# Order of adaLN's gate blocks and timing of the first row loads in a hybrid pooling and linear-attention layer

## The chip, the cores and the metric

The program runs on all 8 NeuronCores of one Trainium2 chip; core b computes sequence b of the batch, and the cores exchange nothing. The metric is the device time of one execution in microseconds, that of the slowest core. The engines of a core are called PE (TensorE), ACT (ScalarE), DVE (VectorE), POOL (GpSimd) and SP (SyncE, which here only issues DMAs).

## The reference, cut to what matters

Each sequence has 4096 tokens of width 1024.

```
mod = silu(c) @ w_ada + b_ada;  shift, scale, gate = split(mod, 3)
h = rmsnorm(x, g_norm) * (1 + scale) + shift
pv, pg, q, k, v, gg, a_low, mg_pool, mg_gla = split(h @ w_in)
pooled = trailing-window mean of pv (windows 2, 4, 8, 16) - pv
y_pool = (pooled @ w_pool_group per group) * pool_scale * silu(pg)
o = chunked gated linear attention(q, k, v, decay from a_low), rmsnorm per head
y_gla = o * silu(gg)
merged = sigmoid(mg_pool) * (y_pool @ w_pool_out) + sigmoid(mg_gla) * (y_gla @ w_gla_out)
y = rmsnorm(x + gate * (merged @ w_out), g_final)
```

The vector `gate` depends on c only. The kernel computes it once, as two products with the last 1024 columns of `w_ada` (blocks `ga0` and `ga1`), spreads it over all partitions in `gate_bc`, and multiplies the two blocks of `w_out` by it (stage `wog`), so that the last product already carries the gate.

## The kernel before, in words

**Turns and stages.** The tokens go through in four turns (p = 0 to 3) of 1024, as two halves of 512. A turn has a front (`al`, `up`, `v`, then `q` and `k`), a middle (`gg`, `pv` with `pg`, `mgp`, `wpo`, `mgg`, 16 products each) and a back (`wgo`, 16 products, and `wo`, 16 products, the latter running on into the front of the next turn). A product is eight matmuls of 128x128 by 128x512 into one PSUM bank. Between the products of the middle stand the small steps of eight attention chunks (`kt`, `sc`, `o`, `d`, `st`, `nrm`, `ot`), and the preparation of the next turn's x: `xs` (ACT squares a tile of x, line 487; POOL takes the root, lines 804 and 806) and `xm` (DVE scales the tile, line 623), for tile s at the middle's places 54 + 5s and 56 + 5s, where `mgp` starts at 48, `wpo` at 64 and `mgg` at 80. In the back, `xb` transposes these tiles.

**One order for all engines.** `all_stages` writes one list of keys (stage, turn, index), and each engine walks it in this order and does its part of every key; nothing overtakes on an engine. Waits are on counted semaphores. PE takes the PSUM bank that has been unused longest (`plan_banks`: four banks during the middle, eight from `wgo` on until the next `gg`) and waits until its reader is through: ACT empties `mgp` and `mgg` (lines 560 and 565), DVE empties `wpo` (line 712), `ga` (line 673), `wgo` (line 747) and, for `ot`, multiplies (line 740). DVE's line 734 is `nrm`, which scales a chunk's output before `ot` transposes it; its factors come from ACT's squares (line 578) over POOL.

**Weights.** The blocks of weights (1024 x 512, 2 MB of float32 in HBM, 1 MB of bf16 in SBUF) rotate through five slots in the order of `blocks_of(p)`. Block n goes into slot n mod 5, and is asked for when the last product of block n - 5 is done (`LAST`, `after`). Nearly all are casting DMAs issued by POOL (line 771); some of the later turns are copies issued by SP. The `wog` scalings of `wo0` stand at `mgg` 8 to 15 on DVE (line 752), those of `wo1` at `wgo` 0 to 7. In turn 0 the order ends with

```
... mgp0 mgp1 wpo0 wpo1 ga0 ga1 mgg0 mgg1 wgo0 wgo1 wo0 wo1
```

and both `ga` products stand behind `wpo` 15.

**SP's queue.** SP walks the same list. It loads the x tiles of the next turn (`load_x`, line 873: tiles 0 and 1 at `yp` 15, tile s + 2 once `xm` of tile s is done) and the rows of x that are added at the end (`load_row`, line 870), rows of 128 tokens (512 KB) into the five buffers `yo`. The first five are asked for together at `ga` 1, once the semaphores show that the earlier contents of these buffers (`ps_bc`, `wg`, `bg_bc`) have been used. SP also stores the folded and the scaled weights (lines 887 and 909), and the outputs (line 916).

Of the kernel before, what the change touches and what calls it, by code (L numbers as in the profile page):

```python
# [17 lines left out]
NYO = 5  # L18
# [16 lines left out]

def blocks_of(p):
    first = ["v0", "v1", "q", "k"] + (["gg0", "wpt0", "gg1", "wpt1"] if p == 0 else ["gg0", "gg1"])
    pool = ["pg0", "pg1"] if p == 0 else ["pv0", "pg0", "pv1", "pg1"]
    return first + pool + ["mgp0", "mgp1", "wpo0", "wpo1"] + (["ga0", "ga1"] if p == 0 else []) + ["mgg0", "mgg1", "wgo0", "wgo1", "wo0", "wo1"]


def front(p):
# [18 lines left out]
def middle(p):  # L61

    dense = []
    for i in range(16):
        dense.append([("gg", p, i)])
        if p == 0:
            dense[-1].append(("fold", 0, i))
    for j in range(8):
        dense += [[("hin", p, 2 * j), ("pv", p, 2 * j)], [("pv", p, 2 * j + 1)],
                  [("pg", p, 2 * j), ("win", p, 2 * j), ("hin", p, 2 * j + 1)],  # L70
                  [("pg", p, 2 * j + 1), ("win", p, 2 * j + 1), ("yp", p, 2 * j), ("yp", p, 2 * j + 1)]]
    for st in ("mgp", "wpo", "mgg"):
        dense += [[(st, p, i)] for i in range(16)]
        if st == "wpo" and p == 0:
            dense[-1] += [("ga", 0, 0), ("ga", 0, 1)]
        elif st == "mgg" and p == 0:
            for k in range(8):
                dense[8 - 16 + k].append(("wog", 0, k))
    at = {}
    for c in range(8):  # L80
        b = 8 + 11 * c
        at.setdefault(b, []).extend([("kt", p, c), ("sc", p, c)])
        at.setdefault(b + 2, []).extend([("o", p, c), ("d", p, c), ("st", p, c)])
        at.setdefault(b + 5, []).append(("nrm", p, c))
        at.setdefault(b + 8, []).append(("ot", p, c))
    if p + 1 < NP:
        for s in range(8):
            at.setdefault(54 + 5 * s, []).append(("xs", p + 1, s))
            at.setdefault(56 + 5 * s, []).append(("xm", p + 1, s))
    out = []  # L90
    for i, g in enumerate(dense):
        out += at.get(i, []) + g
    return out
# [19 lines left out]
def all_stages():  # L113
    out = []
    for a in range(2):
        for s in range(4):
            out += [("xs", 0, 4 * a + s), ("xm", 0, 4 * a + s)]
        out += [("xb", 0, 4 * a + i) for i in range(4)]
    for j in range(8):
        out += [("ada", 0, j), ("mod", 0, j)]  # L120
    rest = []
    for p in range(NP):
        f, qk = front(p)
        for n, g in enumerate(f):
            if n and rest:
                out += rest.pop(0)
            out += g
        out += qk + middle(p) + back(p)
        rest = [g for s in range(4, 8) for g in rows_out(p, s)] + [[("fs", p, 7), ("fy", p, 6)], [("fy", p, 7)]]
    for g in rest:  # L130
        out += g
    return out
# [23 lines left out]
def build_nc():  # L156
# [21 lines left out]
    bank, before = plan_banks(order)  # L178

    seq = [(p, b) for p in range(NP) for b in blocks_of(p)]  # L180
    num = {pb: n for n, pb in enumerate(seq)}
    loads = {}
# [17 lines left out]
    with ExitStack() as es:  # L200
# [89 lines left out]
        S = {n: es.enter_context(nc.semaphore(n)) for n in names}  # L290
# [15 lines left out]
        def n_of(key):  # L306

            return (16 if key[0] in ("win", "hin", "yp", "wog") else PER.get(key[0], 8)) * key[1] + key[2] + 1

        def row_use(m):  # L310

            return (m % NYO, m // NYO + 1) if m < 8 * NP - 5 else (NYO + m - 8 * NP + 5, 1)
# [551 lines left out]
        @block.sync  # L864
        def _(sp):
            def load_row(m):
                b, u = row_use(m)
                if u > 1:
                    sp.wait_ge(y_st[b], 16 * (u - 1))
                sp.dma_start(out=rows[m], in_=x_d[m * 128:(m + 1) * 128, :]).then_inc(r_in[b], 16)  # L870

            def load_x(p, s):
                sp.dma_start(out=xt[s % 2] if p else x0[s], in_=x_d[p * 1024 + s * 128:p * 1024 + (s + 1) * 128, :]).then_inc(x_in[s], 16)

            sp.dma_start(out=cols[:, :], in_=cols_d).then_inc(S["cols_in"], 16)
            for s in range(8):
                load_x(0, s)
            sp.dma_start(out=ps_bc[:, :], in_=ps_d.partition_broadcast(128)).then_inc(S["bc_in"], 16)
            sp.dma_start(out=gh_bc[:, :], in_=gh_d.partition_broadcast(128)).then_inc(S["bc_in"], 16)
            sp.dma_start(out=bg_bc[:, :], in_=bgate_d.partition_broadcast(128)).then_inc(S["bc_in"], 16)  # L880
            sp.dma_start(out=gfin_bc[:, :], in_=gfin_d.partition_broadcast(128)).then_inc(S["bc_in"], 16)
            for key in order:
                st, p, i = key
                n = n_of(key)
                if st == "fold" and i % 8 == 7:
                    sp.wait_ge(S["fold_sb"], n)
                    sp.dma_start(out=scr[i // 8], in_=fold[i // 8].rearrange("p k n -> p (k n)")).then_inc(fold_out[i // 8], 16)
                elif st == "yp" and i == 15 and p + 1 < NP:
                    sp.wait_ge(S["yp"], n)
                    sp.wait_ge(S["h_in"], n)  # L890
                    sp.wait_ge(S["h_out"], 8 * p + 8)
                    load_x(p + 1, 0)
                    load_x(p + 1, 1)
                elif st == "yp" and i == 15:
                    sp.wait_ge(S["yp"], n)
                    sp.wait_ge(S["h_in"], n)
                    sp.wait_ge(S["h_out"], 8 * p + 8)
                    sp.wait_ge(S["l_out"], 6 * p + 6)
                    for m in range(8 * NP - 5, 8 * NP):
                        load_row(m)  # L900
                elif st == "ga" and i == 1:
                    sp.wait_ge(S["fold_sb"], 16)
                    sp.wait_ge(S["ga_sb"], 2)
                    for m in range(NYO):
                        load_row(m)
                elif st == "wog" and i % 8 == 7:
                    cb = i // 8
                    sp.wait_ge(S["wog"], n)
                    sp.dma_start(out=scr[2 + cb], in_=slots[num[(0, f"wo{cb}")] % NSLOT][:, :, :].rearrange("p k n -> p (k n)")).then_inc(wo_out[cb], 16)
                elif st == "xm" and p and i + 2 < 8:  # L910
                    sp.wait_ge(S["x_xn"], n)
                    load_x(p, i + 2)
                elif st == "fy":
                    b, u = row_use(n - 1)
                    sp.wait_ge(S["f_y"], n)
                    sp.dma_start(out=y_out[(n - 1) * 128:n * 128, :], in_=rows[n - 1]).then_inc(y_st[b], 16)
                    if NYO <= n + 3 < 8 * NP - 5:
                        load_row(n + 3)
                for nx in after.get(key, ()):
                    if loads[nx][0] == "copy":  # L920
                        sp.wait_ge(S[st + "_ps"], n)
                        c = COPIES.index(nx[1])
                        if nx[0] == 1:
                            sp.wait_ge((fold_out + wo_out)[c], 16)
                        if key in (("wo", 0, 14), ("wo", 0, 15)):
                            sp.wait_ge(wo_out[i % 2], 16)
                        sp.dma_start(out=slots[num[nx] % NSLOT][:, :, :].rearrange("p k n -> p (k n)"), in_=scr[c]).then_inc(slot_in["copy", num[nx] % NSLOT], 16)
            for m in range(8 * NP - 5 - NYO, 8 * NP):
                b, u = row_use(m)
                sp.wait_ge(y_st[b], 16 * u)  # L930
# [45 lines left out]
```

## Time and profile before

| | before |
|---|---|
| time, median of 3 runs | 1340.04 us (1305.15 to 1470.41) |
| time of the profiled execution | 1303.74 us |
| its span on the slowest core (6) | 1302.1 us; the cores 1294.1 to 1302.1 |
| mean granted clock of PE, cores | 0.979 to 0.993 |
| PE busy | 1218.7 us, 94% of the span |
| DVE, ACT, POOL busy | 47%, 38%, 27% |
| chain that ended last | PE 90%, DMA 7% |
| DMA | 148.47 MB, mean 114 GB/s |

The span runs from the first to the last instruction of a core; the profiled execution's own time is 1.64 us longer. Busy shares are means over stages with different limits, so a stretch of the timeline says more than they do. The granted clock is PE's, as a share of 2.4 GHz. For a DMA the profile gives the time at which it was issued and how long it took to land.

### The profile page before, as it was taken

What the parts mean: (1) busy time and instruction counts of PE and PEld (TensorE: products, weight loads), DVE (VectorE), ACT (ScalarE), POOL (GpSimd) and SP (SyncE); (2) the same over time, 40 slices, a digit from 0 to 9 for tenths busy, and PEclk for the clock granted to TensorE, in tenths of its full rate; (3) what the DMA queues carried; (4) which work ended last, traced back from release to release, by engine and by line L of the source; (5) the groups of instructions that cost most, each with busy time, mean ns of one, the idle gap of its engine ahead of it and who ended that gap; (6) DMA issues with size and microseconds to landing.
All of it is one profiled execution on the core that took longest, in us unless ns stands there. A gap on an engine that the chain in (4) does not pass through costs nothing.

```text
span 1302.1 us, 21954 instructions; the slowest of 8 cores (1294.1 to 1302.1 us)
## 1 busy us (share of the span) xinstructions
PE 1218.7 (94%) x6456; PEld 600.5 (46%) x6576; DVE 607.9 (47%) x992; ACT 501.0 (38%) x1062; POOL 355.3 (27%) x534
## 2 busy tenths in 40 slices
PE   1399999995999999999999999999999999999997
PEld 1244554542444445555444445454544444545443
DVE  2244467351656325544457315735356424635235
ACT  4153354523125345453215444553414534452302
POOL 6000144210432015521342004621242103531043
PEclk9599999998999999999999999999999999999999
DMA  9984551558347833364227922375216941383103
GB/s 216 168 144 93 106 106 36 142 119 191 98 98 188 216 63 61 58 161 114 65 68 188 230 65 47 63 162 152 65 39 173 226 92 39 66 171 73 65 1 130
DMA packets 29504, 148.47 MB, mean 114 GB/s; under 512 B 4368, under 2 KB 4560, under 8 KB 18384
## 3 DMA queue, kind: packets, MB, share of 16 engines
q0 software_dynamic: 12544, 78.22, 35.1%
q1 hardware_dynamic: 16848, 68.84, 15.4%
q8 instruction: 60, 0.98, 0.3%
q14 instruction: 52, 0.43, 0.1%
HBM read 204.29 MB, written 20.97 MB: 173 GB/s over the span
## 4 chain that ended last, share of the span: by engine, by line
PE 90%; DMA 7%; issue 1%; POOL 1%; DVE 1%; SPq 0%; ACT 0%; POOLq 0%; DVEq 0%; ACTq 0%
PE ps L351 65%; PE ps L398 9%; PE ps L439 8%; DMA slot<-w_blocks 3%; DMA rw<-x 3%; PE ps L474 1%; PE ps L461 1%; PE ps L468 1%; PE ps L462 1%; DMA rv<-x 1%; PE ps L367 1%; POOL t L849 1%; PE ps L391 1%; PE ps L416 1%; PE ps L451 1%
## 5 line engine op out<-in xcount | busy, mean ns | idle before, releaser
L351 PE MATMUL ps<-hT,slot 128*128 128x512 bf16 x2872 | 643.9, 379 | 4.0 <-issue 0.2
L351 PEld LDWEIGHTS ps<-hT,slot 128*128 128x128 bf16 x2944 | 286.0, 98 | 328.9 <-issue 2.7
L771 POOL DMA_DIRECT2D slot<-w_blocks x70 | 43.2, 618 | 420.3 <-PE ps L351 284.9
L439 PE MATMUL ps<-slot,t 128*128 128x512 bf16 x500 | 119.0, 379 | 4.0 <-POOL t L849 3.4
L398 PE MATMUL ps<-slot,hT 128*128 128x512 bf16 x500 | 117.3, 383 | 4.2 <-DMA slot<-w_blocks 3.6
L351 PE MATMUL ps<-sgg,slot 128*128 128x512 bf16 x501 | 116.4, 379 | 0.6
L351 PE MATMUL ps<-yp,slot 128*128 128x512 bf16 x500 | 111.2, 379 | 0.6
L849 POOL TENSOR_TENSOR t<-t,tmp 128x512 bf16<-128x512 bf16 x64 | 76.5, 1196 | 100.6 <-DVE tmp L747 100.6
L659 DVE TENSOR_TENSOR rqk<-ps,rw 128x512 bf16<-128x512 f32 x64 | 44.3, 692 | 95.0 <-PE ps L351 58.0
L591 ACT ACTIVATE junkf<-yo 128x1024 bf16<-128x1024 f32 x27 | 28.4, 1052 | 141.4 <-DVE yo L759 141.4
L726 DVE SCALAR_TENSOR_TENSOR G_f<-G_f,decay,ps 128x256 f32<-128x256 f32 x128 | 52.9, 475 | 61.3 <-PE ps L468 61.2
L398 PEld LDWEIGHTS ps<-slot,hT 128*128 128x128 bf16 x512 | 49.8, 98 | 66.6 <-issue 8.8
L439 PEld LDWEIGHTS ps<-slot,t 128*128 128x128 bf16 x512 | 49.8, 98 | 64.9 <-issue 5.7
L747 DVE TENSOR_TENSOR tmp<-ps,yp 128x512 f32<-128x512 f32 x64 | 44.2, 691 | 70.0 <-PE ps L351 63.6
L837 POOL TENSOR_TENSOR yp<-rw 128x512 bf16<-128x512 f32 x64 | 73.6, 1165 | 11.0 <-ACT rw L551 11.0
L351 PEld LDWEIGHTS ps<-yp,slot 128*128 128x128 bf16 x512 | 49.8, 98 | 56.8
L351 PEld LDWEIGHTS ps<-sgg,slot 128*128 128x128 bf16 x512 | 49.2, 98 | 55.4
L717 DVE TENSOR_TENSOR scs<-ps,trimask 128x512 bf16<-128x512 f32 x32 | 22.0, 689 | 111.0 <-PE ps L451 111.0
L712 DVE TENSOR_TENSOR t<-ps,t 128x512 bf16<-128x512 f32 x64 | 44.2, 690 | 48.0 <-PE ps L351 48.0
L583 ACT ACTIVATE S_bf<-G_f,decay 128x256 bf16<-128x256 f32 x128 | 54.5, 496 | 28.9 <-DVE G_f L726 28.9
L565 ACT ACTIVATE yp<-ps 128x512 bf16<-128x512 f32 x64 | 37.3, 594 | 72.9 <-PE ps L351 72.6
L759 DVE TENSOR_TENSOR yo<-ps,yo 128x512 f32<-128x512 f32 x54 | 37.3, 690 | 51.7 <-PE ps L439 42.4
(122 smaller groups left out, 1303.0 us busy)
## 6 DMA issues: line engine op xcount, KB each, us to landing
slot<-w_blocks POOLq DMA_DIRECT2D x70, 1024.0 KB, 11.3
rw<-x SPq DMA_DIRECT2D x29, 512.0 KB, 6.4
yo<-x SPq DMA_DIRECT2D x27, 512.0 KB, 10.7
y<-yo SPq DMA_DIRECT2D x27, 512.0 KB, 5.2
slot<-wscr SPq DMA_DIRECT2D x12, 1024.0 KB, 5.0
y<-rw SPq DMA_DIRECT2D x5, 512.0 KB, 2.6
rv<-x SPq DMA_DIRECT2D x4, 512.0 KB, 11.1
sgg<-w_ada POOLq DMA_DIRECT2D x4, 512.0 KB, 30.5
```

Source lines behind the costliest of these rows:

```text
L351: m = pe.matmul(bk(key), lhsT=slot[:, k, j * 128:(j + 1) * 128], rhs=rhs3[:, k, :], start=(k == 0), stop=(k == 7))
L398: m = pe.matmul(bk(key), lhsT=hT[s // 4][:, k, (s % 4) * 128:(s % 4 + 1) * 128], rhs=sl[:, k, :], start=(k == 0), stop=(k == 7))
L439: m = pe.matmul(bk(key), lhsT=t1[s // 4][:, k, (s % 4) * 128:(s % 4 + 1) * 128], rhs=sl[:, k, :], start=(k == 0), stop=(k == 7))
L565: act.activation(out=ypool[a][:, j, :], in_=bk(key), func=AF.Sigmoid).then_inc(S["mgg_sb"], 1)
L583: m = act.activation(out=S_bf[:, h, :], in_=G_f[:, h, :], func=AF.Copy, scale=decay[:, p % 2, h, i:i + 1])
L659: dve.tensor_tensor(out=(qd if st == "q" else kinv)[:, i, :], in0=bk(key), in1=edge[m % 4], op=ALU.mult).then_inc(S[st + "_sb"], 1)
L712: dve.tensor_tensor(out=t1[a][:, j, :], in0=bk(key), in1=t1[a][:, j, :], op=ALU.mult).then_inc(S["wpo_sb"], 1)
L726: m = dve.scalar_tensor_tensor(out=G_f[:, h, :], in0=G_f[:, h, :], scalar=decay[:, pp % 2, h, pi:pi + 1], in1=pD[:, h * 256:(h + 1) * 256] ...
L747: dve.tensor_tensor(out=tmp[q % 3][:, :], in0=bk(key), in1=ypool[a][:, j, :], op=ALU.mult).then_inc(S["wgo_sb"], 1)
L771: pool.dma_start(out=slots[num[(p, b)] % NSLOT][:, :, :].rearrange("p k n -> p (k n)"), in_=wb_d[WROW[b]]).then_inc(slot_in["cast", num[(p ...
L837: pool.tensor_tensor(out=ypool[a][:, j, :], in0=pl[i % 3], in1=spg[i % 4], op=ALU.mult).then_inc(S["yp"], 1)
L849: pool.tensor_tensor(out=t1[a][:, j, :], in0=t1[a][:, j, :], in1=tmp[tmp_no[key] % 3][:, :], op=ALU.add).then_inc(S["mrg"], 1)
```

## The change

In turn 0 the slot order is changed so that `ga0` stands between `mgp0` and `mgp1`, and `ga1` between `wpo0` and `wpo1`. The two products move accordingly, to behind `mgp` 7 and behind `wpo` 7. SP no longer asks for rows 0 to 4 together at `ga` 1, but for one each at `mgg` 0, 3, 6, 9 and 12 of turn 0, each after that product is done. The other turns keep their order. The kernel's work and its number of DMAs are the same.

```diff
 def blocks_of(p):
     first = ["v0", "v1", "q", "k"] + (["gg0", "wpt0", "gg1", "wpt1"] if p == 0 else ["gg0", "gg1"])
-    pool = ["pg0", "pg1"] if p == 0 else ["pv0", "pg0", "pv1", "pg1"]
-    return first + pool + ["mgp0", "mgp1", "wpo0", "wpo1"] + (["ga0", "ga1"] if p == 0 else []) + ["mgg0", "mgg1", "wgo0", "wgo1", "wo0", "wo1"]
+    if p == 0:
+        return first + ["pg0", "pg1", "mgp0", "ga0", "mgp1", "wpo0", "ga1", "wpo1", "mgg0", "mgg1", "wgo0", "wgo1", "wo0", "wo1"]
+    return first + ["pv0", "pg0", "pv1", "pg1", "mgp0", "mgp1", "wpo0", "wpo1", "mgg0", "mgg1", "wgo0", "wgo1", "wo0", "wo1"]
...
         dense += [[(st, p, i)] for i in range(16)]
-        if st == "wpo" and p == 0:
-            dense[-1] += [("ga", 0, 0), ("ga", 0, 1)]
+        if st == "mgp" and p == 0:
+            dense[-9].append(("ga", 0, 0))
+        elif st == "wpo" and p == 0:
+            dense[-9].append(("ga", 0, 1))
...
-                elif st == "ga" and i == 1:
-                    sp.wait_ge(S["fold_sb"], 16)
-                    sp.wait_ge(S["ga_sb"], 2)
-                    for m in range(NYO):
-                        load_row(m)
+                elif st == "mgg" and p == 0 and i % 3 == 0 and i // 3 < NYO:
+                    sp.wait_ge(S["mgg_ps"], n)
+                    if i == 0:
+                        sp.wait_ge(S["fold_sb"], 16)
+                        sp.wait_ge(S["ga_sb"], 2)
+                    load_row(i // 3)
```

## Rows read from the trace of the kernel before

**Rows 1.** The page, 40 equal slices: tenths busy of PE, tenths of clock granted.

```profile
PE   1399999995999999999999999999999999999997
...
PEclk9599999998999999999999999999999999999999
```

**Rows 2.** Timeline of PE, 236 to 352 us: start, us, instructions, idle before.

```profile
265.44 0.61 PE L474 MATMUL ps<-ident,on 128*128 128x128 bf16 x8
...
283.18 3.62 PE L422 MATMUL ps<-slot,tmp 128*128 128x512 bf16 x16
...
300.92 10.52 PE L351 MATMUL ps<-hT,slot 128*128 128x512 bf16 x47
325.45 1.01 PE L474 MATMUL ps<-ident,on 128*128 128x128 bf16 x8 [14.01 <-ACT yp L565]
...
351.09 1.24 PE L439 MATMUL ps<-slot,t 128*128 128x512 bf16 x5 [0.95 <-POOL t L849]
```

**Rows 3.** Timeline of ACT, 236 to 352 us.

```profile
323.57 1.06 ACT L487 ACTIVATE rw<-rw 128x1024 bf16<-128x1024 f32 x1 [17.77 <-DMA rw<-x]
```

**Rows 4.** The chain of waits in order of time, 225 to 355 us: start, us.

```profile
290.34 33.15 DMA rw<-x
```

**Rows 5.** DMA issues, landings: windows from 283, 285.3, 287 (casts) and 287.7 (row 0).

```profile
slot<-w_blocks POOLq DMA_DIRECT2D x1, 1024.0 KB, 10.1
...
slot<-w_blocks POOLq DMA_DIRECT2D x1, 1024.0 KB, 18.4
...
slot<-w_blocks POOLq DMA_DIRECT2D x1, 1024.0 KB, 24.6
...
yo<-x SPq DMA_DIRECT2D x1, 512.0 KB, 14.5
```

**Rows 6.** Timeline of DVE, 236 to 352 us.

```profile
312.13 1.29 DVE L752 TENSOR_TENSOR slot<-slot,gate_bc 128x512 bf16<-128x512 bf16 x2 [9.15 <-DMA slot<-w_blocks]
313.35 1.65 DVE L734 SCALAR_TENSOR_TENSOR on<-ps,rsq,gh_bc 128x256 bf16<-128x256 f32 x4
```

**Rows 7.** DMA issues, landings: windows 159.2 to 159.85 (SP's store), 239 to 241.

```profile
wscr<-t SPq DMA_DIRECT2D x1, 1024.0 KB, 16.2
...
rw<-x SPq DMA_DIRECT2D x1, 512.0 KB, 10.8
```

**Rows 8.** The page, DMA queues: packets, MB, share of sixteen engines' span.

```profile
q0 software_dynamic: 12544, 78.22, 35.1%
q1 hardware_dynamic: 16848, 68.84, 15.4%
```

**Rows 9.** Core 6 in one stretch: us, busy PE PEld DVE ACT POOL, clock, DMA, GB/s.

```profile
320.00:330.00 10.00, 4.54 (x20) 2.34 (x21) 4.11 (x7) 3.59 (x7) 0.74 (x2) 0.57 0.21 84
```

**Rows 10.** The chain of turn 0, right behind the wait and ten us later.

```profile
326.47 4.62 PE ps L351 x16
...
336.71 3.45 PE ps L351 x16
```

**Rows 11.** The chain of turn 1: the same six products, the first `wo`.

```profile
618.48 10.31 PE ps L351 x47
...
652.12 1.89 PE ps L439 x8
```

**Rows 12.** The cores: core 1's span and clock; its longest PE wait, 100 to 400.

```profile
core 1: 1301.3 us, clock 0.980
...
PE ps L474 <- ACT yp L565: 12.3, 1, 12.3
```

**Rows 13.** Timelines of ACT, DVE and SP's queue (tile 6), around `wpo` and `mgg`.

```profile
252.90 1.05 ACT L487 ACTIVATE rw<-rw 128x1024 bf16<-128x1024 f32 x1
...
294.80 1.05 ACT L487 ACTIVATE rw<-rw 128x1024 bf16<-128x1024 f32 x1
...
261.20 1.65 DVE L734 SCALAR_TENSOR_TENSOR on<-ps,rsq,gh_bc 128x256 bf16<-128x256 f32 x4
...
279.07 0.33 SPq L873 DMA_DIRECT2D rw<-x  x1
```

## The prediction

> **What bounds the kernel now.** I read the 40 slices of the page first. TensorE (PE) is busy nine tenths or more in all but four slices: the first two, in which weights and inputs arrive, the last, and the tenth, 293 to 325 us, with five tenths; the granted clock reads 8 in that slice [rows 1]. So PE sets the end, and what lies around the change is worth only what PE loses in that one place. PE's timeline shows a single long wait there, 14.0 us: six products of stage `mgg` end at 311.44, and the transposes of `ot` start at 325.45 [rows 2]. They wait for a PSUM bank that ScalarE (ACT) has to empty. ACT's timeline shows why it didn't: for the 17.77 us up to 323.57, so from 305.80, it stands before its `xs` of turn 1, tile 7, for a DMA [rows 3]. The chain of waits gives that load of x by itself: asked for at 290.34, landed 33.15 us later [rows 4].
>
> The cause of those 33 us is in the issues. The end of `wpo` and the two gate products (`ga`, from 283.18, [rows 2]) free three slots at once, so three casts of weights go into POOL's queue within 4 us; they land after 10.1, 18.4 and 24.6 us. Five row loads of SP then go ahead of the x tile, the first of which lands after 14.5 us [rows 5]. The third cast is `wo0`, which VectorE (DVE) scales during `mgg`: DVE stands 9.15 us for it, and so normalises chunk 7 (line 734) at 313.35 to 315.0 only [rows 6]. This is a second, shorter wait under the first: even with ACT free, `ot` could not start before 315.0, 3.6 us after PE is ready.
>
> **The change, part by part.**
> *Gate products.* Two products of eight matmuls move from behind `wpo` 15 to behind `mgp` 7 and `wpo` 7: 3.6 us before, 3.6 us after, on PE, their sum unchanged. DVE's two adds (line 673, one operation per block) move with them to stretches in which DVE has room. Net 0. What moves really is the list of slots: each block is loaded when the block five places ahead of it is used up. `wpo1` and `mgg0` are now asked for together at `mgp` 7, `mgg1` at `mgp` 15, `wgo0` and `wgo1` together at `wpo` 7, and behind `wpo` 15 stands `wo0` alone. I check each new margin with the landing of a second cast, 18.4 us [rows 5]. The tightest is `wpo1`: asked for near 240, landed by 259, first used at `wpo` 8, about 270. `mgg0` is needed only at 287, `wgo0` at 318. POOL issues as many casts as before, and in its queue none stands behind a wait that comes later than now.
>
> *The rows.* SP no longer sends five at `ga` 1, but one each after `mgg` 0, 3, 6, 9 and 12. Five issues remain, 0.5 us each, on an otherwise idle queue. New waits on SP: the x tile 7 now stands behind row 0 alone, which waits for `mgg` 0 (about 288.5, earlier than the tile itself was sent). Behind the later rows stand only the stores of the scaled `wo0` and `wo1`, due after `mgg` 15. The rows themselves are first used by `wo` at about 336; row 0 has then 45 us.
>
> *The stall.* x tile 7 is sent near 290 as now. PE restarted 1.9 us after the tile let ACT go on (323.57 to 325.45, [rows 2, 3]), so the stall is nil if it lands by 309.5, 19 us after being sent. The near rows for it: 14.5 us for a first row behind three casts [rows 5], 16.2 us for a store of 1 MB by SP behind two casts, twice this tile's bytes [rows 7]. Both are under 19, and in the changed kernel only `wo0` and the rest of `wgo1` are ahead. The far bound is today's 33.2. I take under 16. For the second wait: `wo0` is asked for 3.45 us later than `wpo`'s end now, near 287.3; with the 2.9 us that DVE takes behind its landing (312.13 to 315.0, [rows 6]) it must land by 308.5, so within 21 us. Lone cast 10.1, second of a group 18.4, third 24.6 [rows 5]: it is first or second, so I take nil, with 3.6 us as the other end.
> The traffic has room for it: casts take 35.1% of sixteen engines for 78.22 MB, so 5.8 us a MB or 6.1 for one; SP's 15.4% for 68.84 MB make 1.5 us for a row [rows 8]. Between 270 and 320 the new order has four casts, five rows and three tiles: 24.4 + 12.2 = 37 us of 50, where four casts, five rows and a tile now stand in 33 us and need 33.6.
>
> So 14.0 us go. Beside them the clock: it was at 2.4 GHz before PE fell idle, and the stretch 320 to 330 reads 0.57, that is mostly the lower level of 1.2 [rows 9]. Sixteen matmuls behind the stall took 4.62 us where sixteen take 3.45 [rows 10]: 1.17; the eight transposes before them took 1.01 where eight took 0.61 at 265.44 [rows 2]: 0.40. Together 15.6 us on core 6.
> A check by another view: from the same six products to the first `wo` it is 50.2 us in turn 0 (300.92 to 351.09) and 33.6 in turn 1 (618.48 to 652.12) [rows 2, 11]: 16.5 us, of which some tenths are DVE's scalings, which stay.
> The time is the slowest core's. Core 1 spans 1301.3 and loses only 12.3 us in that wait [rows 12]; with the same 1.6 of clock it ends at 1287.4, core 6 at 1302.1 - 15.6 = 1286.5. Beside the span lie 1303.74 - 1302.1 = 1.6 us. **Sum: 1289.0, 14.7 us or 1.1% under the profiled execution's 1303.74.** What is late next: POOL's merged sums at the first `wo`, for which PE waits 0.95 us already now [rows 2].
> The median of the three runs before is 1340.04, 2.8% above that execution, while the lowest is 1305.15. I reckon against the profiled one; the same sum against the median would be 1325.3.
>
> **Rivals.**
> *A remainder stays* (0.15). The x tile is in time, but `wo0` lands as late as now, or `wo1`, asked for at about 303 and needed by DVE at about 319, lands after 18.4, 2.4 us late. For it: DVE does stand on that load today [rows 6], and rows 0 to 2 now share the engines with it. Against: two casts fewer ahead. 3.6 us, or 3.6 + 2.4 and 1.6 of clock, remain: 1292.6 to 1296.6.
> *Volume, not order, is the cause* (0.05): tile 7 still takes over 30 us, the stall stays, 1300 to 1306. Against it is the sum of 37 us in 50. That the edit does not do what it says belongs here; but slot order and row waits follow from the code, so I give that next to nothing.
> *A new wait in place of the old* (0.06), the one that ends slower. The pair of casts at `mgp` 7 lands on x tile 2, sent at about 242 and needed by ACT's `xs` at 254.6 (252.90 today, [rows 13]); the pair at `wpo` 7 lands on tile 6. ACT in order holds chunk 5's sums, these POOL's power and DVE's line 734 (261.20 today, so 262.9, [rows 13]), and with it the emptying of `wpo`'s banks. Today tile 2 takes 10.8 us behind one cast; a store of 1 MB behind two took 16.2 [rows 7]. At 16.2 ACT is 4 us late, which four banks hide (4 products of 1.72 = 6.9 us). At 33.2, the slowest tile of today, tile 2 lands at 275.8; between the two rows of today lie 8.3 us, the most that the steps between them take, so PE loses up to 275.8 + 8.3 - 262.9 - 6.9 = 14.3. Tile 6, sent at 279.07 today and, the gate products being ahead of it, 3.45 later then, would come at 315.7, where ACT wants it at 294.80 [rows 13]: 20.9 late, less the 5.6 that ACT may be behind before PE stands (305.80 to 311.44), 15.3. Together 29.6 against 15.6 gained: 1318. Each begins to cost at a landing of about 18 us, and the two eat the gain from 27. The two queues visibly share the engines today, as the rows land between the casts [rows 5].
> The Trainium skill ("DMA: Bandwidth & Descriptors", section on queues, rings and completion order) says that each engine takes turns between the queue rows packet by packet. By that rule tile 2 would not wait for both casts, and this rival would vanish; nothing above needs it.
> *More than expected* (0.04): under 1278, for which I see no mechanism; DVE's and POOL's lighter turn might give 1 us.
>
> **The numbers.** Forecast 0.70: 1289, own range 1284 to 1292. Of the remaining chance, 0.15, 0.05, 0.06 and 0.04 as above. The low end, 1282, is the sum less 7 us, half of what it gains, for terms of which no row tells. From there to 1306 all but the fourth and part of the third are held. The three runs shown don't say at which level a time is read, so the upper end is the sum against their median, 1325. By 2%, which is about what a measurement here can tell from no change, faster would need under 1278: 0.05. Slower needs the third rival at more than its worst row: 0.03. Within 2%: 0.92.
>
> **What would show it.** PE's wait at the `ot` transposes (14.0) gone; ACT's wait for x tile 7 gone or under 4 us, and its landing under 19 us; DVE's 9.15 us before the scaling of `wo0` under 3; clock 1.00 in 300 to 330; the distance from the six products to the first `wo` about 34 us. Wrong would be: ACT waiting for x in 250 to 300, PE waiting within `wpo`, or PE waiting for a slot (`wpo1`).

## The result, and the profile after

The changed kernel takes 1290.11 us (median of 4 runs, 1287.79 to 1290.25). Against the kernel before the ratio is 0.9882, 95% interval 0.9858 to 0.9906, and a second comparison (s12 below) gave 0.9881 (0.9866 to 0.9896). Single executions of several kernels here, the one before among them, took 2 to 20% longer than the rest (the longest 1542.66 us, in s1); the ratios and the times given below leave these out. The profiled execution took 1290.11 us, its slowest core (2) spans 1288.6.

The page after, 40 slices. The five in PE's tenth slice and the eight of its clock [rows 1] have become nines:

```profile
PE   0399999999999999999999999999999999999997
...
PEclk9599999999999999999999999999999999999999
```

The timelines of PE, ACT and DVE in the kernel after, core 2 (start, us, instructions, idle before). They answer to [rows 2, 3, 6]. PE goes from the six products to the transposes of `ot` with no wait, ACT squares tile 7 at 306.20 without waiting, and DVE starts on `wo0` at once (no bracket):

```profile
301.64 10.31 PE L354 MATMUL ps<-hT,slot 128*128 128x512 bf16 x47
311.78 0.61 PE L477 MATMUL ps<-ident,on 128*128 128x128 bf16 x8
...
335.83 1.89 PE L442 MATMUL ps<-slot,t 128*128 128x512 bf16 x8 [0.93 <-POOL t L852]
...
263.02 1.06 ACT L490 ACTIVATE rw<-rw 128x1024 bf16<-128x1024 f32 x1 [1.80 <-DMA rw<-x]
...
306.20 1.05 ACT L490 ACTIVATE rw<-rw 128x1024 bf16<-128x1024 f32 x1
...
303.40 1.29 DVE L755 TENSOR_TENSOR slot<-slot,gate_bc 128x512 bf16<-128x512 bf16 x2
305.21 1.66 DVE L737 SCALAR_TENSOR_TENSOR on<-ps,rsq,gh_bc 128x256 bf16<-128x256 f32 x4 [0.52 <-POOL rsq L847]
```

From the six products to the first `wo` it is 335.83 - 301.64 = 34.2 us, 50.2 before [rows 2]. The issues (KB, us to landing): `wgo1` (second of the pair at `wpo` 7), `wo0`, row 0, tile 7, and tile 3, which stands behind the new pair at `mgp` 7:

```profile
slot<-w_blocks POOLq DMA_DIRECT2D x1, 1024.0 KB, 17.3
...
slot<-w_blocks POOLq DMA_DIRECT2D x1, 1024.0 KB, 12.9
...
yo<-x SPq DMA_DIRECT2D x1, 512.0 KB, 12.0
...
rw<-x SPq DMA_DIRECT2D x1, 512.0 KB, 12.9
...
rw<-x SPq DMA_DIRECT2D x1, 512.0 KB, 14.2
```

Tile 7 takes 12.9 us for 33.15 [rows 4], `wo0` 12.9 for 24.6 [rows 5]. The clock reads 1.00 in the stretch that stood at 0.57 [rows 9], and in the ten us before it:

```profile
310.00:320.00 10.00, 9.95 (x54) 4.76 (x52) 3.48 (x6) 2.98 (x5) 0.60 (x1) 1.00 0.93 272
320.00:330.00 10.00, 9.95 (x64) 5.29 (x65) 8.62 (x16) 0.00 (x0) 7.09 (x6) 1.00 0.75 107
```

The cores of the kernel after:

```profile
core 1: 1285.8 us, clock 0.985
core 2: 1288.6 us, clock 0.982
...
core 6: 1286.2 us, clock 0.985
```

### The profile page after: what moved, and what is told of

It is laid out like the page before. It is cut to its first block, busy times and chain, and to the rows that moved or that the text cites. A ratio compares the mean times of both kernels' runs of the same rounds, so it can differ in the third digit from the quotient of the medians.

```text
span 1288.6 us, 21958 instructions; the slowest of 8 cores (1284.0 to 1288.6 us)
## 1 busy us (share of the span) xinstructions
PE 1218.1 (95%) x6455; PEld 599.8 (47%) x6576; DVE 607.7 (47%) x992; ACT 501.1 (39%) x1062; POOL 355.6 (28%) x534
## 4 chain that ended last, share of the span: by engine, by line
PE 89%; DMA 5%; issue 2%; DVE 2%; POOL 1%; ACT 0%; POOLq 0%; DVEq 0%; SPq 0%; ACTq 0%
PE ps L354 65%; PE ps L401 9%; PE ps L442 8%; DMA slot<-w_blocks 3%; PE ps L477 1%; PE ps L464 1%; PE ps L465 1%; PE ps L471 1%; DMA rw<-x 1%; DMA rv<-x 1%; PE ps L370 1%; POOL t L852 1%; PE ps L394 1%; PE ps L419 1%; PE ps L454 1%
## 5 line engine op out<-in xcount | busy, mean ns | idle before, releaser
L720 DVE TENSOR_TENSOR scs<-ps,trimask 128x512 bf16<-128x512 f32 x32 | 22.1, 689 | 111.1 <-PE ps L454 111.1
## 6 DMA issues: line engine op xcount, KB each, us to landing
sgg<-w_ada POOLq DMA_DIRECT2D x4, 512.0 KB, 30.3
```

## The experiments

All of them are edits of one of the two kernels. "The rows' block" is the branch of SP that calls `load_row` for rows 0 to 4.

**Order alone (s1).** The new order, the rows in one batch:

```diff
-                elif st == "mgg" and p == 0 and i % 3 == 0 and i // 3 < NYO:
+                elif st == "mgg" and p == 0 and i == 0:
...
-                    load_row(i // 3)
+                    for m in range(NYO):
+                        load_row(m)
```

> The new slot order alone: gate products at mgp 7 and wpo 7, but the five rows still asked for in one batch, after mgg 0, ahead of x tile 7. Theory A (the tile is late because of all that is ahead of it, three casts and five rows): with the pair wgo0/wgo1 asked for 16 us earlier only wo0 and a rest of wgo1 share the engines with it. Five rows and the tile are 9 us of the sixteen engines, wo0 and the rest 8, so the tile lands 17 to 19 us after it is sent (308 to 310), PE waits 0 to 2 us at the ot transposes, ratio to before 0.988 to 0.990. DVE does not wait for wo0. Rival R (the batch of rows is the cause, the order does little): the tile takes over 25 us, PE waits over 6 us there, ratio 0.993 to 1.000.

Ratio 0.9878 (0.9857 to 0.9900). ACT waited 1.02 us for tile 7, which landed 15.1 us after it was sent (expected: 17 to 19), and PE did not wait. Theory A holds: the order alone brings all of the gain.

**Spread rows alone (s2).** The kernel before with the rows' block of the change:

> The spread rows alone: slot order of before with both gate products behind wpo 15 and three casts at once, rows asked for one by one at mgg 0, 3, 6, 9, 12. Theory A: tile 7 has one row ahead of it on its queue and lands after 13 to 18 us, so ACT no longer holds PE; what is left is the second wait, wo0 third in the group of casts, landing 22 to 25 us after it is asked for, so that DVE waits 6 to 9 us and PE 1 to 4 us at the ot transposes. Ratio 0.989 to 0.993, DVE's line 734 for chunk 7 at 311 to 313. Rival R (rows are all): PE's wait is gone, DVE waits under 3 us for wo0, ratio 0.988. Rival O (order is all): tile 7 still over 25 us, ratio above 0.996.

Ratio 0.9919 (0.9898 to 0.9939). Timelines of ACT, DVE and PE:

```profile
311.99 1.06 ACT L487 ACTIVATE rw<-rw 128x1024 bf16<-128x1024 f32 x1 [5.53 <-DMA rw<-x]
...
312.12 1.29 DVE L752 TENSOR_TENSOR slot<-slot,gate_bc 128x512 bf16<-128x512 bf16 x2 [8.48 <-DMA slot<-w_blocks]
...
315.13 0.77 PE L474 MATMUL ps<-ident,on 128*128 128x128 bf16 x8 [3.04 <-ACT yp L565]
```

These are the slowest core's, where the tile ends last; on the other seven, PE waits 0.8 to 3.0 us for DVE's line 734. The waits of DVE and PE and the ratio came as expected, the tile did not: with a single row ahead it took 22.1 us, not 13 to 18. Two thirds of the gain are there with the rows alone. The rest is held back by both late transfers, the tile and `wo0`.

**Tile 7 ahead of the rows (s3).** The kernel before; the rows' block is moved behind the load of tile 7:

```diff
                 elif st == "xm" and p and i + 2 < 8:
                     sp.wait_ge(S["x_xn"], n)
                     load_x(p, i + 2)
+                    if p == 1 and i == 5:
...
+                        for m in range(NYO):
+                            load_row(m)
```

> Before, with one exchange on SP: x tile 7 is sent first and the batch of five rows right behind it. Everything else, three casts at once included, is as before. Theory A with its second wait: the tile lands within 12 us, ACT's 17.8 us are gone, wo0 lands as late as before (24 to 25 us), DVE waits 9 us for it, chunk 7 is normalised by 315, and PE waits 3 to 4 us at the ot transposes instead of 14. Ratio 0.990 to 0.992. Rival N (there is no second wait: DVE has room until PE needs it): PE does not wait and the ratio is 0.988. Rival V (volume): the tile still takes over 20 us.

Ratio 0.9925 (0.9909 to 0.9941). DVE and PE:

```profile
313.23 1.29 DVE L752 TENSOR_TENSOR slot<-slot,gate_bc 128x512 bf16<-128x512 bf16 x2 [9.08 <-DMA slot<-w_blocks]
...
316.25 1.01 PE L474 MATMUL ps<-ident,on 128*128 128x128 bf16 x8 [3.63 <-DVE on L734]
```

This is the second wait by itself. ACT's wait is gone, the stall is now put down to DVE's line 734, and it is the 3.6 us that the prediction read out of [rows 6]. From core to core it follows DVE's wait for `wo0`: where DVE waits 4.3 us, PE doesn't wait for it, at 6.1 it waits 0.6, at 9.1 it waits 3.6 or 3.7. The tile took 13.6 us (expected: under 12), `wo0` 24.6.

**The batch at the place where `ga` 1 now stands (s4).** The changed kernel with the rows' block of before, so the batch goes out behind `wpo` 7, together with the pair `wgo0`/`wgo1`:

> The new slot order, with the rows in one batch at ga 1 as before the change, which now stands behind wpo 7, together with the pair wgo0/wgo1. This puts all the weight on x tile 6, sent near 283 behind five rows and two casts asked for near 271. Theory A: 7.6 us of rows and 12.2 of casts are through by about 291, tile 6 lands by 292 where ACT wants it at 295, tile 5 (sent just ahead) under 12 us, tile 7 under 10: no wait of PE over 1 us in turn 0 between 250 and 320, ratio 0.988 as for the full change. Rival D (the new wait of my prediction): tile 5 or 6 over 18 us, ACT held for x in 280 to 300 and PE with it for over 3 us, ratio 0.990 or more.

Ratio 0.9955 (0.9939 to 0.9971): more than half of the gain is lost. ACT and PE:

```profile
302.79 1.06 ACT L490 ACTIVATE rw<-rw 128x1024 bf16<-128x1024 f32 x1 [8.97 <-DMA rw<-x]
...
304.67 3.57 PE L354 MATMUL ps<-hT,slot 128*128 128x512 bf16 x8 [7.71 <-ACT yp L568]
```

Theory A fell, rival D holds: tile 6, sent at 281.44, took 21.3 us. My sum had left out `wo0`, asked for at 286 while tile 6 was still waiting: it landed at 299.9, the tile at 302.7. So the new wait of the prediction's third rival is real; it needs the rows ahead of the tile to come about. It also corrects the price: of 9.0 us for which ACT stood, PE lost 7.7, where I had granted 5.6 us of cover.

**The tile in two halves (s5).** As s3, with tile 7 as two DMAs of 512 columns:

```diff
+                if p == 1 and s == 7:
+                    sp.dma_start(out=xt[1][:, 0:512], in_=x_d[1920:2048, 0:512]).then_inc(S["x_half"], 16)
+                    sp.dma_start(out=xt[1][:, 512:1024], in_=x_d[1920:2048, 512:1024]).then_inc(x_in[s], 16)
+                    return
```

> The kernel with x tile 7 ahead of the rows, and this tile sent as two DMAs of half the columns: the same bytes, rows of 2 KB instead of 4 KB, so twice the pieces. Theory T (the engines take turns between SP's and POOL's queue by piece, whatever its size; so SP gets about one 512 KB transfer through for each cast that is queued, which is why the first row took 14 us, the next 22): the second half lands at about 22 us, like the second transfer on SP before, where the whole tile took 13.6, and ACT waits 5 to 7 us for it. Theory S (the engines share by bytes or time): both halves are in by 13 to 15 us, and ACT does not wait. PE in either case waits 3 to 4 us for DVE's line 734.

The issues of the two halves:

```profile
rw<-x SPq DMA_DIRECT2D x1, 256.0 KB, 13.7
...
rw<-x SPq DMA_DIRECT2D x1, 256.0 KB, 20.5
```

The first half takes as long as the whole tile did in s3, 13.6, with half the bytes, and the second 7 us more. That fits theory T and not S. ACT waited 3.62 us (expected 5 to 7), PE 2.4 for DVE (expected 3 to 4). The one run took 1290.07 us.

**The casts in halves (s8).** As s3, with `wgo0`, `wgo1` and `wo0` each as two DMAs of half the columns:

```diff
+                if p == 0 and b in HALF:
+                    sl = slots[num[(p, b)] % NSLOT]
+                    pool.dma_start(out=sl[:, 0:4, :]..., in_=wb_d[WROW[b], :, 0:2048]).then_inc(S["half_" + b], 16)
+                    pool.dma_start(out=sl[:, 4:8, :]..., in_=wb_d[WROW[b], :, 2048:4096]).then_inc(...)
+                    return
```

> The kernel with x tile 7 ahead of the rows, and the three casts wgo0, wgo1, wo0 sent as two DMAs of half the columns each: the same bytes, twice the pieces at half the size. Theory T (turns by piece): each turn that POOL's queue takes is half as long, so the tile lands after 8 to 11 us instead of 13.6, and the rows behind it sooner as well (the first after 13 to 17 instead of 21.9); wo0 as a whole lands later than 24.6, at 26 to 31, and PE waits 5 to 9 us for DVE's line 734. Theory S (by bytes or time): the tile stays at 13 to 14, wo0 at 24 to 25, PE's wait 3 to 4 us.

The issues of tile 7, of the row behind it and of `wo0`'s second half:

```profile
rw<-x SPq DMA_DIRECT2D x1, 512.0 KB, 12.0
...
yo<-x SPq DMA_DIRECT2D x1, 512.0 KB, 16.6
...
slot<-w_blocks POOLq DMA_DIRECT2D x1, 512.0 KB, 27.2
```

PE's longest wait there (waiter, releaser, total us, times, longest):

```profile
PE ps L477 <- DVE on L737: 6.8, 1, 6.8
```

The first row lands at 16.6 us for 21.9 in s3, `wo0` at 27.2 for 24.6 and PE's wait is 6.8 for 3.6, all inside theory T's ranges. The tile itself gained only 1.6 us and missed its range (8 to 11). Part of the reason shows in the packets: in s3 as in s8, SP's queue has none in the first 4.2 us behind the issue of the tile (289.6 to 293.8 and 288.2 to 292.4), so that time doesn't shrink with the pieces. What makes these 4.2 us, and why the rest went only from 9.4 to 7.8, is open. One run gave 1297.45 us.

**Only `ga0` moved (s6).**

```diff
+        return first + pool + ["mgp0", "ga0", "mgp1", "wpo0", "wpo1", "ga1", "mgg0", "mgg1", "wgo0", "wgo1", "wo0", "wo1"]
...
+        if st == "mgp" and p == 0:
+            dense[-9].append(("ga", 0, 0))
+        elif st == "wpo" and p == 0:
+            dense[-1].append(("ga", 0, 1))
```

> Only ga0 is moved (slot behind mgp0, product behind mgp 7); ga1 stays behind wpo 15, and the rows are asked for in one batch there as before. wgo0 is then asked for at wpo 7, and two casts instead of three (wgo1, wo0) stand at the end of wpo. Theory T: the first two rows go through with these two casts, by about 304, then nothing is ahead but 1.5 us each: tile 7 lands 18 to 21 us after it is sent, PE waits 0 to 2 us, DVE under 3 us for wo0, ratio 0.988 to 0.990. Rival B (both gate products have to be away from there, two casts are nearly as bad as three): the tile over 25 us, PE waits over 5 us, ratio over 0.993.

Ratio 0.9969 (0.9957 to 0.9981). The tile's issue:

```profile
rw<-x SPq DMA_DIRECT2D x1, 512.0 KB, 28.3
```

and the timelines of ACT and PE:

```profile
317.38 1.06 ACT L491 ACTIVATE rw<-rw 128x1024 bf16<-128x1024 f32 x1 [13.43 <-DMA rw<-x]
...
319.26 1.01 PE L478 MATMUL ps<-ident,on 128*128 128x128 bf16 x8 [9.67 <-ACT yp L569]
```

My expectation missed by 7 us of landing, and for the same reason as in s4: I had counted the two casts at the end of `wpo` and not `wo1`, asked for at 302.11 while rows and tile were still queued. In the numbers rival B came out; its claim that both gate products have to be away from there does not hold once the rows are spread (s9).

**Rows late (s7).** The order of before, the rows' block behind `wgo` 0:

```diff
-                elif st == "ga" and i == 1:
+                elif st == "wgo" and p == 0 and i == 0:
+                    sp.wait_ge(S["wgo_ps"], n)
```

> The slot order of before, three casts at once, but the five rows are asked for only behind wgo 0, so that nothing of SP but tile 7 stands in their way. Theory T with the second wait: tile 7 lands after 12 to 15 us, ACT does not wait; wo0 gains the 6 us of engine time of the rows only where these took turns with it, so it lands after 21 to 24 us and PE still waits 0.5 to 3 us at the ot transposes for DVE: ratio 0.989 to 0.991. Rival R (the rows are what makes wo0 late): wo0 within 19 us, no wait, 0.988. The rows are in before the first wo needs row 0: no wait of DVE's line 759 over 2 us.

Ratio 0.9889 (0.9871 to 0.9907), not to be told from the full change. Tile 7 took 13.9 us, `wo0` 21.0. DVE still waited for it, but PE did not wait at `ot`, where I expected 0.5 to 3 us (on two of the other cores it did, 0.9 and 1.2 us):

```profile
310.28 1.29 DVE L752 TENSOR_TENSOR slot<-slot,gate_bc 128x512 bf16<-128x512 bf16 x2 [5.53 <-DMA slot<-w_blocks]
```

**One gate moved, rows spread (s9).** s6 with the rows' block of the change:

> Only ga0 moved, as in s6, but the rows asked for one by one at mgg 0, 3, 6, 9, 12. Tile 7 then has one row ahead of it on SP's queue and two casts on POOL's. Theory T (SP gets one transfer through per cast that is queued): row 0 lands with wgo1, the tile with wo0, 13 to 18 us after it is sent; ACT waits 0 to 2 us, DVE 0 to 4 for wo0, PE not at all: 1288 to 1291 us. Rival B (with ga1 where it was the group of casts is too dense whatever the rows do): the tile over 20 us, PE waits over 2 us, over 1292.

1288.51 us (one run, so no ratio). The tile took 18.0 us; ACT waited 1.41 us for it, DVE 3.08 for `wo0`, and PE not:

```profile
306.13 1.06 ACT L491 ACTIVATE rw<-rw 128x1024 bf16<-128x1024 f32 x1 [1.41 <-DMA rw<-x]
...
304.98 1.29 DVE L756 TENSOR_TENSOR slot<-slot,gate_bc 128x512 bf16<-128x512 bf16 x2 [3.08 <-DMA slot<-w_blocks]
```

**The batch early (s10).** The full order, the batch right behind `wpo` 15:

```diff
-                elif st == "mgg" and p == 0 and i % 3 == 0 and i // 3 < NYO:
+                elif st == "wpo" and p == 0 and i == 15:
```

> The full slot order, and the five rows in one batch right after wpo 15, some 2 to 5 us earlier than in s1, to see whether s1 kept its gain only because its batch came late. Theory T: one cast (wo0) and a rest of wgo1 are queued, so row 1 lands with wo0 at 299 to 302 and rows 2 to 5 and the tile follow at about 1.5 us each: tile 7 lands after 15 to 19 us, PE waits under 1 us at the ot transposes: 1287 to 1291 us. Rival E (the moment of the batch decides): the tile over 22 us, PE waits over 3 us, over 1292.

1289.58 us (one run); ACT waited 1.86 us for tile 7, which landed 16.8 us after its issue, and PE not. That is theory T's range; the moment of s1's batch was not what saved it.

**Both remedies (s11), and the change again (s12).** s11 is the full order with the rows' block of s7; s12 the changed kernel itself.

> The full slot order, and the rows only behind wgo 0, so that both remedies stand together and nothing but tile 7 is on SP's queue. If PE's wait at the ot transposes was all that could be gained here, as I think, the ratio is 0.988 as for either remedy that ends this wait, ACT and DVE wait under 1 us for tile 7 and wo0, and nothing is added. Rival G (contention still costs something in the full change): 0.986 or less. The rows land before DVE's line 762 of turn 0 needs them: it waits under 2 us for a DMA.

> The changed kernel once more, beside s11 on one chip. Ratio 0.988 plus or minus 0.002, PE without a wait over 1 us in turn 0 from 100 us on, ACT waiting 1 to 3 us for x tile 3 within wpo with no effect on PE.

s11: 0.9882 (0.9865 to 0.9898), no wait for tile 7 or `wo0` on any core; for tile 3 ACT waits 1.7 to 2.8 us on three of them. s12: 0.9881 (0.9866 to 0.9896), ACT 1.86 us for tile 3. The two remedies do not add, and no version here beats the change.

## Why the prediction was right, and where it was not

**The stall and the sum.** The 14.0 us, the clock and the idle ACT are gone, and the parts are of the size that the sum gave them. Core 6 went from 1302.1 to 1286.2, 15.9 us for 15.6. Core 1 went from 1301.3 to 1285.8, 15.5 for the 13.9 that I gave it. The time is 1290.11 for 1289.0. A piece of that agreement is luck: the slowest core is now core 2, which should have ended at 1297.9 - 12.2 - 1.6 = 1284.1 and took 1288.6. Its last `v` products of the front begin 3.85 us later, long before anything that the change touches. On cores 1 and 6 they begin 1.1 us earlier, and so much of the 15.5 and 15.9 is not the change's. PE's timeline of core 2, then of core 6, in the kernel before:

```profile
78.74 12.25 PE L398 MATMUL ps<-slot,hT 128*128 128x512 bf16 x56
...
82.09 12.25 PE L398 MATMUL ps<-slot,hT 128*128 128x512 bf16 x55
```

and in the kernel after:

```profile
82.59 12.25 PE L401 MATMUL ps<-slot,hT 128*128 128x512 bf16 x55
...
81.01 12.25 PE L401 MATMUL ps<-slot,hT 128*128 128x512 bf16 x56
```

In turn 1, where both kernels have the same order, core 2 also has a wait behind an x tile (ACT stands 2.78 us for it) that the others have not, or for 0.2 to 0.3 us only:

```profile
548.01 3.61 PE L354 MATMUL ps<-hT,slot 128*128 128x512 bf16 x16 [1.52 <-ACT t L563]
```

Both are differences from one execution to the next, which a sum over one trace does not hold.

**The gate products.** Net 0 holds (PE busy 1218.1 us for 1218.7, each on its slowest core). The pair at `mgp` 7 took 12.3 us and, by the median of 16.1 for both, 19.9, more than the 18.4 with which I had checked the margins; they were wide enough, as PE waits for no slot there.

**The second wait under the first** is the best confirmed step: s3 shows it as 3.63 us of PE on DVE, and s7 shows that it goes when `wo0` lands after 21.0 instead of 24.6 us. I had asked for a landing within 21.

**Two near rows were too kind.** I took the 14.5 us of the first row [rows 5] and the 16.2 us of the store [rows 7] as near bounds for a tile with one row ahead of it. In s2 a tile with exactly that and three casts took 22.1. In the changed kernel one cast was queued where s2 had three, so 12.9 came out and the step held; its reason was weaker than it looked. The rows of before could have told it. Row loads of the kernel before, medians of the first three, of the second to fourth, and of the third and fourth:

```profile
yo<-x SPq DMA_DIRECT2D x3, 512.0 KB, 22.2
...
yo<-x SPq DMA_DIRECT2D x3, 512.0 KB, 30.3
...
yo<-x SPq DMA_DIRECT2D x2, 512.0 KB, 31.1
```

So the second took 22.2 us, the third 30.3 and the fourth 2 x 31.1 - 30.3 = 31.9. By the issue times (287.75, 288.12, 288.66, 289.15) the four land at 302.3, 310.3, 319.0 and 321.1, the casts (issued at 283.89, 285.62, 287.34, 303.96) at 294.0, 304.0, 311.9 and 320.0: one row for each cast, as long as there are casts.

**The rival that ends slower.** Its mechanism showed in small: ACT waits for x within `wpo` on six of the eight cores, 1.80 us on core 2 and up to 3.0 on core 6, where it did not before. It is tile 3 (14.2 us, 6.3 before), not tile 2 (13.6 us for 10.8). PE felt nothing. I wrote that wrong would be "ACT waiting for x in 250 to 300"; that sign was set too sharp. The Trainium skill ("DMA: Bandwidth & Descriptors", section on queues, rings and completion order) says that each engine takes turns between the queues packet by packet. The trace agrees: 128 packets of POOL's queue and 133 of SP's in the same 8 us (the last section has the rows). But what I concluded from it, that this rival would vanish, was wrong. Just these turns make a tile of a quarter of a cast's source bytes take about as long as the cast, so that the rival stands, as s4 shows.

**The traffic sum** (37 us of work in 50) gave the right answer for the changed kernel and is too coarse as a tool: it led me astray in s4 and s6. Where the queue is never empty, the tile at its end waits for casts too that are asked for after it.

**The step that failed: the level and the noise of the time before.** The sum goes from the profiled execution's 1303.74 us, and its mechanism and size came out. What failed is what I set beside it. I left open at which level the time before is read, and I wrote that 2% is "about what a measurement here can tell from no change" and put the gain of 1.1% under "within 2%" with 0.92. Against the median of the three runs, 1340.04, the forecast of 1289 reads as a gain of 3.8%; measured is 1.2%. The level was that of the profiled execution and of the lowest run (1305.15): a fourth run took 1304.84, and of 25 more runs of the kernel before, made beside the experiments, 22 took 1301.8 to 1307.2. As to the noise, the interval came out 0.24% to either side. A gain of 1.2% is five times that, so this was a clear gain, told as if it might not be seen. I had taken the scatter of three runs (1305 to 1470) for the noise of the comparison. The upper end of the range, 1325, came from their median and stood 35 us too high for the same reason. The forecast's own range, 1284 to 1292, would have done.

## What to carry to other kernels

Look for the load that the engine in front of the critical one waits for, and count what is queued when it is issued and until it lands, on its own queue and on the other: here one late 512 KB tile held ScalarE for 17.8 us, and through PSUM TensorE for 14.0. Several remedies shorten such a wait and they do not add: fewer casts at once and the rows later each end it, the rows spread end two thirds of it. The cheapest edit (s7, the rows later) brought the same as the reordering. After removing the named wait in thought, look for the next one below it, as the 3.6 us on DVE, and when sizing the margins use the second transfer on the queue and not the first.

## What the runs showed of the hardware

While casting loads of 2 MB (1 MB as written, one piece for each of 128 partitions) are queued on POOL's queue, SP's queue gets about one load of 512 KB (128 pieces of 4 KB) through for each. The packets show it (packets, MB, share of sixteen engines). In the kernel before, 296 to 304 us:

```profile
q0 software_dynamic: 128, 0.92, 74.6%
q1 hardware_dynamic: 133, 0.48, 24.0%
```

and in s8, where the casts' pieces have half the size, 304 to 312 us:

```profile
q0 software_dynamic: 232, 0.86, 62.1%
q1 hardware_dynamic: 236, 0.89, 41.2%
```

Both queues get as many packets through as the other, whatever the packets hold. So the landings of before are 8 to 9 us apart, and 1.2 to 2.1 us once those casts are done. Halving the tile's pieces made it two such steps (13.7 and 20.5 us), halving the casts' pieces brought the next row 5.1 us behind the tile instead of 8.8 (s8: 288.17 + 12.0 and 288.65 + 16.6; s3: 289.60 + 13.6 and 290.08 + 21.9). So a small load behind such casts pays by its number of pieces and not by its bytes. The casts are slowed by it much less: `wo0` took 21.0 us with one SP load beside it (s7), 24.6 with six (s3).
